# Seven block products for B of a gated convolution, and transfers that finish C's weight split

**Profile.** The page is one execution under the profiler, slowest core; times in us unless marked ns, Lnnn a source line. Parts: engine busy times, 40 slices in busy tenths (PEclk is TensorE's granted clock), DMA queues, the critical chain, the costliest instruction groups (busy, mean ns, idle before and its releaser), DMA issues.

```text
span 1055.3 us, 18201 instructions
## 1 busy us (share of the span) xinstructions
PE 1047.5 (99%) x6910; PEld 958.1 (91%) x6910; DVE 888.9 (84%) x1267; ACT 544.3 (52%) x779; POOL 41.8 (4%) x24
## 2 busy tenths in 40 slices
PE   9999999999999999999999999999999999999998
PEld 8888888889999999889888888888999999988897
DVE  6777775999999998997888678689999999899685
ACT  6588773745544555633352323365455545563432
POOL 0232230000000000000000000000000000000000
PEclk9999999999999999999999999999999999999999
DMA  8121112232233222223223232232332333223212
GB/s 339 52 70 50 54 65 80 80 121 98 100 119 119 86 113 109 74 107 120 86 104 120 80 120 80 86 115 81 120 119 84 114 119 98 90 100 120 81 70 80
DMA packets 16970, 106.26 MB, mean 101 GB/s; under 512 B 1888, under 2 KB 2272, under 8 KB 6432
## 3 DMA queue, kind: packets, MB, share of 16 engines
q1 hardware_dynamic: 16560, 104.86, 27.5%
q10 hardware_dynamic: 288, 0.56, 0.2%
q0 software_dynamic: 80, 0.26, 0.1%
HBM read 103.59 MB, written 2.10 MB: 100 GB/s over the span
## 4 chain that ended last, share of the span: by engine, by line
PE 97%; DVE 1%; DMA 0%; ACT 0%; issue 0%; DVEq 0%
PE bank L501 32%; PE bank L502 31%; PE bank L503 31%; PE bank L668 1%; PE bank L654 0%; DMA first_raw<-weights_in 0%; PE bank L656 0%; PE bank L540 0%; PE bank L575 0%; DVE mid_lo L1502 0%; PE bank L897 0%; PE bank L909 0%; PE bank L554 0%; PE bank L546 0%; DVE second L1679 0%
## 5 line engine op out<-in xcount | busy, mean ns | idle before, releaser
L501 PE MATMUL bank<-x_hi,split 128*128 128x256 f32 (+1 forms) x704 | 204.3, 290 | 0.0
L502 PE MATMUL bank<-x_lo,split 128*128 128x256 f32 (+1 forms) x704 | 203.5, 289 | 0.0
L503 PE MATMUL bank<-x_hi,split 128*128 128x256 f32 (+1 forms) x704 | 203.5, 289 | 0.0
L502 PEld LDWEIGHTS bank<-x_lo,split 128*128 128x128 f32 x704 | 132.3, 188 | 3.0 <-issue 0.5
L501 PEld LDWEIGHTS bank<-x_hi,split 128*128 128x128 f32 x704 | 132.3, 188 | 3.0 <-issue 0.5
L503 PEld LDWEIGHTS bank<-x_hi,split 128*128 128x128 f32 x704 | 132.3, 188 | 2.5
L501 PE MATMUL bank<-x_hi,s_hi 128*128 128x256 f32 x480 | 134.3, 280 | 0.0
L502 PE MATMUL bank<-x_lo,s_hi 128*128 128x256 f32 x480 | 133.9, 279 | 0.0
L503 PE MATMUL bank<-x_hi,s_lo 128*128 128x256 f32 x480 | 133.9, 279 | 0.0
L1815 DVE TENSOR_TENSOR split<-raw,split 128x2048 fp32r<-128x2048 f32 x51 | 116.7, 2289 | 17.0 <-ACT split L1194 15.4
L1194 ACT ACTIVATE split<-raw 128x2048 fp32r<-128x2048 f32 x51 | 97.7, 1915 | 59.5 <-DVE work L1810 48.2
(11 more groups left out here) (280 smaller groups left out, 2366.8 us busy)
## 6 DMA issues: line engine op xcount, KB each, us to landing
raw<-weights_in SPq DMA_DIRECT2D x82, 1024.0 KB, 4.8
raw<-weights_in SPq DMA_DIRECT2D x12, 768.0 KB, 4.2
work<-x SPq DMA_DIRECT2D x4, 512.0 KB, 12.5
raw<-weights_in SPq DMA_DIRECT2D x4, 512.0 KB, 3.7
out<-head SPq DMA_DIRECT2D x3, 512.0 KB, 2.7
head<-head_in SPq DMA_DIRECT2D x1, 768.0 KB, 8.9
first_raw<-weights_in SPq DMA_DIRECT2D x3, 192.0 KB, 5.3
first_raw<-weights_in SPq DMA_DIRECT2D x1, 576.0 KB, 7.6
```

The costliest lines, as they stand in the source:

```text
L501: pe.matmul(o, lhs[0], rhs[0], start=start, stop=False, skip_group_check=True)
L502: pe.matmul(o, lhs[0], rhs[1], start=False, stop=False, skip_group_check=True)
L503: return pe.matmul(o, lhs[1], rhs[0], start=False, stop=stop, skip_group_check=True)
```

**Starting point.**

| what | value |
|---|---|
| time, median of 3 runs (lowest, highest) | 1059.04 us (1057.34, 1060.87) |
| profiled execution: time, span | 1057.44 us, 1055.3 us |
| busy share: TensorE, weight loads, VectorE, ScalarE, GpSimd | 99%, 91%, 84%, 52%, 4% |
| granted TensorE clock, mean | 0.999 of full |
| chain that ended last: TensorE's share | 97% |
| one pair (B, C, X) of the convolution, 592.50 to 624.10 us | 31.60 us; TensorE 31.60, VectorE 22.60, ScalarE 9.66, GpSimd 0.00 busy |
| a 1024 KB weight load, issue to landing (median of 82) | 4.8 us |

**Task.**

```python
def short_conv_mixer(h, w_in, conv_w, w_out):
    bcx = h @ w_in                      # 512x1024 times 1024x3072
    b_gate = bcx[..., :D_MODEL]
    c_gate = bcx[..., D_MODEL:2 * D_MODEL]
    xp = bcx[..., 2 * D_MODEL:]
    u = c_gate * xp
    u_conv = lax.conv_general_dilated(...)   # causal, depthwise, 3 taps
    return (b_gate * u_conv) @ w_out
```

**Modification.** For pairs 1 to 3 B is now computed by `winograd` too, so its weights come in block order and go through `forms`. The order of a pair becomes C, B, X. B leaves its banks without `rstd`; that factor is applied to the output projection's result instead. C's weights of pairs 1 to 3 are no longer split by VectorE: ScalarE writes the high part and the negated high part, in two halves, and GpSimd issues one transfer per half that adds the raw weights to the negated high part in place. The high part of the mixed pair moves from VectorE to ScalarE. Pair 0 keeps a plain B, after C.

```diff
@@ gpsimd
+            n = 0
+            for pair in range(1, K_PAIRS):
+                s = pair % 2
+                for half in range(2):
+                    cols, n = slice(half * SLOT // 2, (half + 1) * SLOT // 2), n + 1
+                    pool.wait_ge(negated, n)
+                    pool.dma_start(w_lo[s][:, cols], raw[s][:, cols], accum_op=ALU.add).then_inc(rest_added, 16)
+                pool.wait_ge(rest_added, 16 * n)
+                pool.nop().then_inc(w_split[s], 1)
@@ tensor
-            for c in range(0, 12, 3):
-                chunk(c % 2, [0, 1], A, ready=None if c else made)
-                if c == 0:
+            for pair in range(K_PAIRS):
+                s = pair % 2
+                chunk(s, [2, 3], A, ready=None if pair else made)
+                if pair:
+                    winograd(1 - s, UP_BANK, conv_block)
+                else:
                     stat(6, KD)
-                chunk((c + 1) % 2, [2, 3], A)
-                if c == 0:
+                    chunk(1, [0, 1], A)
                     pe.wait_ge(x_split, T.add("x", K_PAIRS))
-                winograd(c % 2, GATE_BANK, conv_block)
+                winograd(s, GATE_BANK, conv_block)
@@ scalar
+            def mixed_hi(m):
+
+                for b in range(2):
+                    act.wait_ge(mix_made, m + b + 1)
+                    take(tile(u_hi, m + b), mix_b[b])
+
+            def split_by_halves(s):
+
+                k = T.add(f"slot{s}")
+                act.wait_ge(raw_loaded[s], (k - 1) * 16)
+                act.wait_ge(chunk_done[s], k - 1)
+                for half in range(2):
+                    cols = slice(half * SLOT // 2, (half + 1) * SLOT // 2)
+                    hi = act.activation(w_hi[s][:, cols], raw[s][:, cols], ACT.Copy)
+                    act.activation(w_lo[s][:, cols], raw[s][:, cols], ACT.Copy, scale=-1.0).then_inc(negated, 1)
+                    if half:
+                        hi.then_inc(hi_split[s], 1)
...
+            for pair in range(1, K_PAIRS):
+                s = pair % 2
+                blocks_hi(1 - s)
+                sums_hi_of(1 - s)
+                taps(2 * pair - 2)
+                mixed_hi(2 * pair - 2)
+                banks_used(dict(b2=1, b3=1))
+                copy(1, 1)
+                copy(1, 5)
                 blocks_hi(s)
                 sums_hi_of(s)
-                split(1 - s)
+                copy(1, 6)
+                copy_last(1, 1 - s)
+                if pair < K_PAIRS - 1:
+                    split_by_halves(1 - s)
+                else:
+                    split(1 - s)
                 copy(0, 1)
                 copy(0, 5)
                 copy(0, 6)
                 copy_last(0, s)
@@ vector
-            def mixer_out(all_banks):
+            def mixer_out(all_banks, scale=None):
...
                     for h, b in enumerate(banks):
-                        add_result(b, 2 * c + h)
+                        if scale is not None:
+                            do(v.tensor_tensor(tile(work, h), bank[b][:, :], scale, ALU.mult))
+                    settle()
+                    for h, b in enumerate(banks):
+                        add_result(b, 2 * c + h, None if scale is None else tile(work, h))
...
+            for pair in range(1, K_PAIRS):
+                s = pair % 2
+                corners(1 - s)
+                forms_split(1 - s)
+                conv_mix(2 * pair - 2)
+                done(s)
+                drained_part(mix_y, 2, rstd2)
+                mixed_rests(2 * pair - 2)
+                next_forms(s)
+                top_left(1, b_half)
+                forms_split(s)
+                top_right(1, b_half)
+                corners_b(1 - s)
+                if pair < K_PAIRS - 1:
+                    T.add(f"slot{1 - s}")
+                    next_forms(s)
+                else:
                     split(1 - s)
                 top_left(0, u_half)
                 top_right(0, u_half)
@@ weight order on the host
-                for part in range(3):
+                for part in (1, 0, 2):
...
-                    yield block_order(chunk) if part == 2 else chunk
+                    yield block_order(chunk) if part == 2 or part == 0 and m else chunk
```

More of the change, by code:

```diff
@@ L351, in build @@
         part_summed, u_made = sem("part_summed"), sem("u_made")
+        mix_made = sem("mix_made")
+        negated, rest_added = sem("negated"), sem("rest_added")
         gate_scaled, result_added = sem("gate_scaled"), sem("result_added")
@@ L1371, in taps @@
                     act.activation(mix_y[b], mix_u[b], ACT.Copy, scale=tap(CONV - 1, m + b)).then_inc(taps_started, 1)
-            for c in range(0, 12, 3):
-                s = c % 2
-                if c > 0:
-                    split(1 - s)
-                    taps(c // 3 * 2 - 2)
+            def mixed_hi(m):
[12 more added lines that the diff above has]
+                        hi.then_inc(hi_split[s], 1)
+            blocks_hi(0)
+            sums_hi_of(0)
+            split_by_halves(1)
+            copy(0, 1)
+            copy(0, 5)
+            copy(0, 6)
+            copy_last(0, 0)
+            banks_used(dict(b0=1, b1=1, b2=1, b3=1, b5=1, b7=1))
+            for pair in range(1, K_PAIRS):
[7 more added lines that the diff above has]
+                copy(1, 5)
                 blocks_hi(s)
                 sums_hi_of(s)
-                split(1 - s)
+                copy(1, 6)
[4 more added lines that the diff above has]
+                    split(1 - s)
                 copy(0, 1)
@@ L1384, in _ @@
                 copy_last(0, s)
+                banks_used(dict(b1=1, b3=1, b5=1, b7=1))
             split(1)
             taps(KD - 2)
-            banks_used({f"b{b}": 4 for b in (0, 1, 2, 3, GATE_BANK + 1, GATE_BANK + 3)})
+            mixed_hi(KD - 2)
             mixer_out(CONV_OUT_BANKS, "ffn_norm1")
@@ L1721, in _, with add_result @@
             heads((HEADS - 2) * SEQ)
-            def add_result(b, m):
-                drain(b, v.tensor_tensor(at(xT, m), bank[b][:, :], at(xT, m), ALU.add))
+            def add_result(b, m, scaled_result=None):
+                drain(b, v.tensor_tensor(at(xT, m), bank[b][:, :] if scaled_result is None else scaled_result, at(xT, m), ALU.add))
             def add_scaled(b, m):
@@ L1898, in winograd_round, with mixed_rests @@
                 inner_product(f, 1, (UP_BANK + 3,))
-            def inner_operands(f, tiles):
+            def mixed_rests(m):
                 for b in range(2):
[L1902 to L1905, removed]
+                    taken()
+                    ready(lo(tile(u_lo, m + b), mix_b[b], tile(u_hi, m + b)))
+                all_ready()
             def inner_rests(ms):
@@ L2111, in conv_mix @@
                 for b in range(2):
[L2112 to L2115, removed]
+                    v.tensor_tensor(mix_b[b], mix_b[b], mix_y[b], ALU.mult).then_inc(mix_made, 1)
+                v.wait_ge(mix_made, m + 2)
             def drained_part(tiles, b0, scale):
@@ L2121, in drained_part, with b_half, corners_b, next_forms @@
                 landed(b0, b0 + 1)
+            def b_half(m, half):
+                return mix_b[m][:, half * HT:(half + 1) * HT]
+            def corners_b(s):
+                done(s)
+                b = UP_BANK
+                v.wait_ge(drained[b], T.add(f"b{b}"))
+                do(v.tensor_tensor(b_half(1, 1), copies[1][0], copies[1][1], ALU.add))
+                drain(b + 3, v.tensor_tensor(b_half(1, 0), bank[b + 3][:, 0:HT], copies[1][0], ALU.add))
+                settle()
+                landed(b + 1, b + 2, b + 3)
+            def next_forms(s):
+                for n in range(2):
+                    wait(v, sums_split[n], T.now(f"sums{n}"))
+                forms(s)
             forms(0)
@@ L2131, in _ @@
             settle()
[L2132 to L2136, removed]
-                    split(1 - s)
[L2138 to L2145, removed]
+            drained_part(mix_y, 2, rstd2)
+            done(1)
+            for b in range(2):
+                drain(b, v.tensor_copy(mix_b[b], bank[b][:, :]))
+            landed(0, 1)
+            T.add("slot1")
+            next_forms(0)
+            top_left(0, u_half)
+            top_right(0, u_half)
+            for pair in range(1, K_PAIRS):
[3 more added lines that the diff above has]
+                conv_mix(2 * pair - 2)
+                done(s)
+                drained_part(mix_y, 2, rstd2)
+                mixed_rests(2 * pair - 2)
[8 more added lines that the diff above has]
+                else:
+                    split(1 - s)
                 top_left(0, u_half)
@@ L2150, in _ @@
             conv_mix(KD - 2)
+            mixed_rests(KD - 2)
             clear_acc()
-            mixer_out(CONV_OUT_BANKS)
+            mixer_out(CONV_OUT_BANKS, rstd[:, :])
             ffn(None)
```

**Effect.** The edit hardly moved the run time (+0.5%).

The changed kernel takes 1063.93 us (median of 4 runs, 1062.65 to 1064.06), the kernel before 1059.12 us beside it (1057.34 to 1060.87): ratio 1.005, 95% interval 1.0037 to 1.0064. It is 4.8 us slower. The forecast was 1063.6 us.

A forecast was written before the change was run, and what follows sets the result against it. TensorE was taken to bound the stage, never idle at full clock. Sum: 1059.0 - 3.2 (fewer columns) + 2.4 + 2.1 (late copies) + 3.3 (transfers) = 1063.6 us, range 1059 to 1075.

The forecast's parts named there:

- The gain: TensorE in B of three pairs: seven block products take 9.80 us against 10.88 for a plain chunk, at most 3.2 us back.
- The copy of B's sixth product: On ScalarE behind both activations splitting X's blocks: ready 9.1 us after B starts, wanted at 8.4; costs 2.4 us in all.
- The copy of X's first product behind four half activations: On ScalarE: copy ends 5.0 us after X starts, wanted at 4.2; about 0.7 us, three times, 2.1 us.
- The adding transfers: GpSimd's transfers for C's weights: landing takes 7 us with 6 left, so C waits about 1.1 us, three times, 3.3 us.
- The extra scaling at the end: On VectorE at the output projection: 1.3 us a pair more, which should fit its slack and cost nothing.

**Why the prediction was right in its total and wrong in its parts.**

**The outcome and its main cause.** The kernel became 4.8 us slower because the new B, which opens four accumulator banks at once, includes the two in which C's result still lies: TensorE stood 1.78 us at the start of B in each of the three pairs, 5.3 us, until VectorE had emptied them. With C's result put into two other banks, and nothing else changed, this wait was gone, and the kernel took 2.5 us more than the one before instead of 4.8; the rest of the 5.3 us was taken up by a second wait that the first had hidden (below). That the forecast of 1063.6 us met the measured 1063.93 is luck: it left out this wait of 5.3 us, and three other steps were too high by 2.4, 0.4 and 2.3 us, 5.1 together.

**The gain, forecast at 3.2 us: right.** Seven block products take 9.80 us and a plain chunk 10.88 us, also for B. With C in other banks, its split put back and one copy moved, the stage was 1.44 us shorter than before the change, and the 1.8 us still missing stood in the trace as waits.

**The copy of B's sixth product, forecast at 2.4 us: the mechanism was right, but it cost nothing here.** The forecast followed the copy behind ScalarE's two block activations to 9.1 us after B's start, against 8.4 us when TensorE wants it. Its end was 9.3 us after the end of C, close to that; but B started 1.7 us later than the forecast assumed, so the copy came in time. Once C lay in other banks, the wait appeared at exactly this place, 1.07 us three times, where the forecast had 0.8. The step that failed is the assumption that B starts when C ends: the forecast's 9.1 us are counted from the start of VectorE's drain of C, as if B started with it, and it listed what B's last product needs and never what its first one needs. In the trace of the kernel before the drain took 1.29 us, and the kernel's text shows that C and the new B use the same two banks.

**The copy of X's first product behind four half activations, forecast at 2.1 us: right, measured 1.67 us.** TensorE waited 0.39 us in pair 0 and 0.62 and 0.66 in the next two. There the four activations take about 0.95 us from start to start and the copy ends 4.7 us after X starts, where the forecast had 5.0. In pair 0 they start 0.3 us earlier against X, because ScalarE has no last product of a B to copy ahead of them.

**The adding transfers, forecast at 3.3 us: mis-sized, measured 1.02 us, once.** The forecast took 7 us to landing from the one transfer that GpSimd issued before (6.7 us for 256 KB); of the new ones, 512 KB each, the second one, which C waits for, took 5.4, 5.4 and 6.6 us in the three pairs. About 5.7 us remained from its issue until C wanted its weights, close to the forecast 6, so C had to wait only in the last pair. The step that failed is the price: one transfer of another shape gave 7 us for all three pairs, and only the last came near it. The forecast also never asked whether the transfers were needed: with C's split put back on VectorE and ScalarE, the kernel lost both this wait and the one for X's copy, and the stage was 3.0 us shorter. VectorE's subtraction of 2.29 us fell into a gap in which it waited for weights anyway.

**The extra scaling at the end, forecast to fit its slack: right.** In the changed kernel the four chunks of the output projection took 43.53 us on TensorE (670.62 to 714.15), four times 10.88, and no wait follows them.

So a change whose arithmetic promised 1.08 us a pair met three kinds of wait, of 0.4 to 1.8 us each, and hid a fourth of 1.07 us behind the largest.

**What to carry to other kernels.**

When a stage gets shorter by about 1 us, list for its first, middle and last product everything that each waits for, and begin with the accumulator banks: a group of banks opened together waits for the slowest reader of any of them. A wait that is removed may uncover one that was hidden behind it, so a late consumer makes an intermediate copy look free; here the same copy cost nothing in one bank layout and 3.2 us in another. Work is worth moving off an engine only where that engine sets the pace: read its idle time and the releaser in that very stretch before moving it.

**What the runs showed of the hardware that was not expected.**

The same block products ran about 1% slower through most of an FFN in some executions, with the granted clock unchanged at 1.00. The busy time by stage of the changed kernel, in the first FFN (first row) and the second (last row); the columns are window, length, then busy us and instruction count of TensorE, its weight loads, VectorE, ScalarE, GpSimd, granted clock, DMA share and GB/s:

```profile
300.00:340.00 40.00, 40.00 (x345) 40.00 (x344) 38.07 (x51) 20.40 (x29) 0.00 (x0) 1.00 0.30 107
...
780.00:820.00 40.00, 40.00 (x342) 40.00 (x341) 38.34 (x50) 21.15 (x30) 0.00 (x0) 1.00 0.29 105
```

and the same windows of the kernel with C in other banks, its split put back and the one copy moved, where it is the first FFN that takes longer:

```profile
300.00:340.00 40.00, 40.00 (x342) 40.00 (x342) 37.69 (x49) 20.56 (x29) 0.00 (x0) 1.00 0.32 108
...
780.00:820.00 40.00, 40.00 (x346) 40.00 (x345) 38.46 (x51) 20.36 (x28) 0.00 (x0) 1.00 0.33 122
```

The slower rows have three or four matmuls fewer in 40 us: 84 matmuls of 256 columns take 9.89 us instead of 9.80. Within the slow stretch there is no wait, but it begins at one. In the changed kernel's second FFN the 176 matmuls from 740.10 to 760.51 us start every 116.6 ns; then TensorE waits for a copy,

```profile
761.07 0.39 PE L513 MATMUL bank<-x_hi,s_hi 128*128 128x256 f32 x1 [0.29 <-ACT work L1218]
```

stops briefly once more, and from 762.94 to 935.13 us they start every 117.8 ns. In the first FFN of that other kernel the pitch goes from 116.7 to 117.8 ns at two short stops, at 248.7 and 250.4 us. The kernel before makes the same two stops and goes on at 116.7 ns, so a stop does not always bring the slower pitch; what decides was not tried and stays open.

In the changed kernel's trace this makes the second FFN about 1.9 us longer (the 2 us of the span outside the stage). In the changed stage itself, two stretches behind such stops (565.64 to 571.19 and 584.01 to 604.31 us) run at the slower pitch too and lose about 0.24 us: that is the rest that the waits left unexplained. Single executions of one kernel differ by more than one such FFN: the kernel before was timed from 1057.46 to 1061.10 us on one chip. That the slower pitch is the reason there is not shown; it is why the verdicts above rest on the stage's length in the traces as well as on the medians.
